# ScalarE copies the queries ahead of a weight split, and the bias table is loaded inside the first projection stage

### What does this kernel compute?

```python
shift, scl, gate = jnp.split(c @ w_ada + b_ada, 3, axis=-1)
h = x * (1 + scl[:, None]) + shift[:, None]
qa, ka, va, za, qb, kvb, gb, zb = jnp.split(h @ w_in, IN_OFFSETS, axis=-1)
...
o_a = dilated_attention(heads(qa, H_A) * qscale, heads(ka, H_A), heads(va, H_A), rel_bias[:, :H_A].T)
...
kc = compress(k_c, cmp_pe[0], cmp_w1[0], cmp_w2[0])     # silu(blocks @ w1) @ w2
vc = compress(v_c, cmp_pe[1], cmp_w1[1], cmp_w2[1])
...
o_b = nsa_attention(q_b, kc, vc, k_s, v_s, k_w, v_w, jax.nn.sigmoid(gb), tbl_b)
...
y = jnp.concatenate([o_a * jax.nn.silu(za), o_b * jax.nn.silu(zb)], axis=-1) @ w_out
return layer_norm(ALPHA * x + (1 + gate[:, None]) * y, ln_g, ln_b)
```

### Which lines change?

It does two things. On SyncE's queue the four transfers of the bias table (512 KB each), which stood behind the last piece of queries, are issued two behind piece `p1` 4 and two behind piece `p1` 5 of the first projection stage. On ScalarE the three query operations are issued ahead of the high split of the first compression piece (`W1[0]`), and the high split of the first value piece (`VA[0]`) moves from between them to behind `keys_hi(5, 5, ka_done, 2)`. The orders of VectorE, GpSimd and TensorE stay.

```diff
+        def bias_half(eng, half):
+            for h0, step, r0 in ((H_A + R_B * half, 1, 0), (half, 2, 4)):
+                src = bass.AP(rows.tensor, h0 * TROW, [[1, OWN], [step * TROW, 4], [1, SEQ]])
+                eng.dma_start(T[OWN * half:OWN * half + OWN, r0:r0 + 4, :], src).then_inc(t_in, 16)
...
                 if n == PLACE["p1", KT - 1]:
                     sp.dma_start(xo, xo_in).then_inc(own_in, 16)
+                if n == PLACE["p1", 4]:
+                    sp.wait_ge(row_out, 16)
+                    bias_half(sp, 0)
+                if n == PLACE["p1", 5]:
+                    bias_half(sp, 1)
                 if n == 8:
                     sp.wait_ge(row_set, 1)
                     sp.dma_start(rows, trow).then_inc(row_out, 16)
 
-            sp.wait_ge(row_out, 16)
-            for half in range(2):
-                for h0, step, r0 in ((H_A + R_B * half, 1, 0), (half, 2, 4)):
-                    src = bass.AP(rows.tensor, h0 * TROW, [[1, OWN], [step * TROW, 4], [1, SEQ]])
-                    sp.dma_start(T[OWN * half:OWN * half + OWN, r0:r0 + 4, :], src).then_inc(t_in, 16)
             sp.dma_start(W2, w2_in.rearrange("v j p d -> p v j d")).then_inc(w2_loaded, 16)
             for n in range(after_q, len(STREAM)):
                 load(n)
...
             keys_hi(4, 4, ka_done, 1)
-            split_hi(W1[0])
             queries_y()
-            split_hi(VA[0])
             queries_hi(0)
             queries_hi(1)
+            split_hi(W1[0])
             keys_hi(5, 5, ka_done, 2)
+            split_hi(VA[0])
             act.wait_ge(gb_done, 1)
```

### Where does the old version spend its time?

One profiled execution on the slowest core, in us unless ns is written; L12 is line 12 of the kernel. 1 busy time (PEld: TensorE's weight loads), 2 busy tenths in 40 slices (PEclk: granted clock), 3 DMA queues, 4 the chain that ended last, 5 costly groups with the idle time before them and its releaser, 6 DMA issues.

```text
span 174.3 us, 2371 instructions; the slowest of 8 cores (169.9 to 174.3 us)
## 1 busy us (share of the span) xinstructions
PE 153.8 (88%) x880; PEld 113.6 (65%) x880; DVE 101.4 (58%) x165; ACT 62.0 (36%) x100; POOL 46.6 (27%) x47
## 2 busy tenths in 40 slices
PE   6969798999999999993399999799699999999950
PEld 5548586888788688422377888578488736556730
DVE  0066566765676586700193473999997960493074
ACT  2234235514551671000645237228053442134300
POOL 6606052112211203400406963807405000000000
PEclk9996999999999999999756999999999999999995
DMA  5999999999989999999429999996499799850001
GB/s 108 258 275 290 320 353 320 265 257 321 367 285 335 329 349 301 179 218 250 198 78 359 274 290 341 289 298 243 134 300 305 244 315 329 264 104 0 4 0 60
DMA packets 14116, 42.75 MB, mean 245 GB/s; under 512 B 2148, under 2 KB 2532, under 8 KB 14104
## 3 DMA queue, kind: packets, MB, share of 16 engines
q1 hardware_dynamic: 13924, 42.49, 80.9%
q10 hardware_dynamic: 180, 0.11, 0.3%
HBM read 42.29 MB, written 0.30 MB: 244 GB/s over the span
## 4 chain that ended last, share of the span: by engine, by line
PE 50%; DMA 24%; DVE 13%; issue 4%; SPq 4%; ACT 3%; DVEq 0%; ACTq 0%
DMA raw<-in_stream 24%; PE ps L864 10%; PE ps L827 6%; PE ps L828 5%; PE ps L829 5%; PE ps L910 4%; PE ps L860 4%; DVE raw_lo L590 4%; PE ps L1138 3%; PE ps L1039 3%; PE ps L983 3%; PE ps L1000 2%; DVE lg L713 2%; SPq L362 2%; DVE c_bc L742 2%
## 5 line engine op out<-in xcount | busy, mean ns | idle before, releaser
L590 DVE TENSOR_TENSOR raw_lo<-raw,w_hi 128x1024 fp32r<-128x1024 f32 x13 | 22.0, 1696 | 25.1 <-ACT w_hi L456 25.1
L456 ACT ACTIVATE w_hi<-raw 128x1024 fp32r<-128x1024 f32 x21 | 21.9, 1052 | 22.3 <-DMA raw<-in_stream 22.3
L417 POOL TENSOR_TENSOR raw_lo<-raw,w_hi 128x1024 fp32r<-128x1024 f32 x8 | 19.8, 2490 | 36.1 <-ACT w_hi L456 36.1
L423 POOL TENSOR_TENSOR h_lo<-h_full,h_hi 128x512 fp32r<-128x512 f32 x8 | 12.7, 1590 | 39.5 <-ACT h_full L511 39.5
L465 ACT ACTIVATE lg<-lg,small 128x512 f32<-128x512 f32 x12 | 8.7, 724 | 29.1 <-DVE small L691 29.1
L691 DVE CUSTOM_DVE_ANT_0 lg<-ps,tb 128x512 f32<-128x512 f32 x12 | 8.2, 687 | 13.8 <-PE ps L829 13.8
L827 PE MATMUL ps<-w_hi,h_hi 128*128 128x512 f32 x32 | 13.2, 411 | 3.1 <-DVE raw_lo L590 3.1
L910 PE MATMUL ps<-raw,ho 128*64 128x512 f32 x64 | 15.4, 603 | 0.0
L511 ACT ACTIVATE h_hi<-raw,small 128x512 fp32r<-128x512 f32 x8 | 6.5, 813 | 22.6 <-DVE small L600 22.6
L864 PE MATMUL ps<-h_hi,w_hi 128*128 128x512 f32 x48 | 13.4, 417 | 0.0
L864 PE MATMUL ps<-h_lo,w_hi 128*128 128x512 f32 x48 | 13.2, 393 | 0.0
(11 more groups left out here) (172 smaller groups left out, 287.0 us busy)
## 6 DMA issues: line engine op xcount, KB each, us to landing
raw<-in_stream SPq DMA_DIRECT2D x70, 512.0 KB, 8.5
raw<-in_stream SPq DMA_DIRECT2D x8, 256.0 KB, 8.2
tb<-bias_rows SPq DMA_DIRECT2D x4, 512.0 KB, 13.5
lg<-in_xo SPq DMA_DIRECT2D x1, 256.0 KB, 5.9
tb<-in_xres SPq DMA_DIRECT2D x1, 256.0 KB, 7.2
tb<-in_ln_g SPq DMA_DIRECT2D x2, 128.0 KB, 5.5
tb<-in_ln_b SPq DMA_DIRECT2D x2, 128.0 KB, 5.4
out<-after_h SPq DMA_DIRECT2D x2, 128.0 KB, 1.8
```

Of the source, the lines that this page charges most:

```text
L417: nc.gpsimd.tensor_tensor(part(1, n), src, part(0, n).bitcast(F32), ALU.subtract).then_inc(lo_pool, 1)
L423: nc.gpsimd.tensor_tensor(hlv[:, k, :], h_full[:, SEQ * (k % 2):SEQ * (k % 2) + SEQ], hhv[:, k, :].bitcast(F32), ALU.subtract).then_inc(hl ...
L456: nc.scalar.activation(part(0, n), src, ACT.Copy).then_inc(hi_set, 1)
L590: nc.vector.tensor_tensor(part(1, n), src, part(0, n).bitcast(F32), ALU.subtract).then_inc(lo_dve, 1)
```

### How fast was the old version?

| | |
|---|---|
| time, median of 2 runs | 178.67 us (178.14 to 179.2) |
| profiled execution | 176.12 us |
| its span (slowest core, core 3) | 174.3 us; all cores 169.9 to 174.3 |
| PE busy | 153.8 us (88%) |
| PEld / DVE / ACT / POOL busy | 113.6 / 101.4 / 62.0 / 46.6 us |
| DMA moved | 42.75 MB, mean 245 GB/s |
| chain that ended last | PE 50%, DMA 24%, DVE 13%, issue 4% |

### Faster or slower?

New time over old: 1.068, so slower.

The change makes the kernel slower: 190.64 us (median, 188.4 to 194.15) against 178.2 us, a ratio of 1.068 with a 95% interval of 1.062 to 1.075. The forecast was 181 us with a range up to 187.

A forecast was written before the change was run, and what follows sets the result against it. TensorE and the DMA were taken to alternate as the bound. -3.3 us for the queries, -1.4 for the clock and +7 for the delayed projection gave 2.3 us more than 178.67, about 181 us, range 174.5 to 187.

The forecast's parts named there:

- 7 us for the delayed projection: First projection stage: loading the 2 MB bias table there delays TensorE by 7 us, none given back before the scores.
- some of it absorbed: Projection stage: pieces already landed absorb some of the table's cost, 7.3 us at 287 GB/s or 10 at 210.
- 3.3 us from the queries: Query transposes to first scores: without ScalarE's wait for the first compression piece, scores start near 88, about 3.3 us sooner.
- a new idle of some 4 us: Ahead of the first scores: TensorE idles some 4 us, since the value piece's splits still precede the low queries.
- 1.4 us back from the clock: TensorE around the scores: the shorter idle costs less granted clock, one to four us back, entered as -1.4.
- The dearest price that the forecast named for the table: Projection stage: 2 MB cost 10 us at 210 GB/s, the rate of the stretch where the bias was loaded.

### Why was the prediction wrong?

**The main cause.** The kernel became 12.4 us slower because the 2 MB bias table, loaded into the saturated projection stage in transfers that write only 64 partitions each, held back the projection's weights: TensorE's plain queries started at 86.0 us instead of 71.3 on the average core, 14.7 us late. With this move alone they started at 84.7 and the kernel took 187.14 us (before beside it 180.68); with the new ScalarE order alone at 72.1, and the time did not change (ratio 0.998, 0.987 to 1.009).

**The step that failed: 7 us for the delayed projection.** The forecast saw the mechanism, a DMA at share 0.96 and a TensorE busy 16.91 of 17 us, and sized the term at 7 us, by the rate of the stage (2 MB at 287 GB/s are 7.3 us), with some of it absorbed. It measured 14.7 us, twice as much. Two things were missed.

First, the table does not move at the stage's rate. Two stretches of core 3 and one of core 5 in the changed kernel, while the table's transfers are on their way (stretch, length, busy PE, PEld, DVE, ACT, POOL; granted clock, DMA share, GB/s):

```profile
31.00:36.00 5.00, 2.28 (x11) 1.68 (x10) 1.29 (x2) 1.46 (x2) 0.00 (x0) 0.87 1.06 149
51.00:58.00 7.00, 7.00 (x26) 5.50 (x25) 1.44 (x3) 1.06 (x1) 1.34 (x1) 0.70 1.08 154
...
44.00:48.00 4.00, 4.00 (x13) 3.42 (x14) 1.81 (x3) 1.56 (x2) 1.27 (x1) 0.50 1.07 205
```

An estimate from these rows: 2.1 MB take 14 us of a full DMA at 150 GB/s and 10 us at 205, not 7. The profile of before held such a stretch already, on core 3, where the table stood behind the queries:

```profile
70.00:72.00 2.00, 2.00 (x11) 1.17 (x11) 1.97 (x4) 0.00 (x0) 1.79 (x3) 1.00 1.04 158
72.00:75.00 3.00, 3.00 (x17) 1.00 (x15) 0.85 (x2) 0.00 (x0) 0.00 (x0) 1.00 1.06 211
```

I read a longer stretch with an average of 210 GB/s and did not ask why a DMA with share 1.09 moved so much less than the 287 GB/s at share 0.96. Part of the cause is the 64 partitions: with rows of the same length from the weight stream in the table's place, the plain queries started at 86.9 us when each transfer wrote 64 partitions, and at 80.2 us when each wrote 128. The times go the same way, 193.13 us (188.94 to 204.72) against 185.17 (184.03 to 185.71). So 6.6 of 15.6 us are the width of the transfers in this pair, and 9.0 us are what 2 MB cost even so. The source made no such difference: with 64 partitions the plain queries started at 86.0 us for the small table itself, at 86.9 for aligned rows of the weights and at 83.7 for rows at shifted addresses; against this last one the width is worth 3.5 us. Each of these starts is the mean of the cores in one execution. The Trainium skill, page "SBUF — State Buffer", section "Door 1: The DMA port swizzle (why [64,N] ≈ [32,N])", states that partitions 0 to 63 are reached by 8 of the 16 ports, with a limit of about 218 GB/s against 436. The trace agrees on the direction: a full DMA moved 205 GB/s in a stretch of core 5, near that limit, and 149 to 154 on core 3, below it; with the wide transfers it moved 267 to 330. The measurement decides the sizes.

Second, little or nothing was absorbed. With half of the table in these places the queries came 6.5 us late, with all of it 14.7. By cores, the plain queries of core 5 came 9.0 us late (72.94 to 81.97), near the 10 us of its rate, and those of core 3 19.7 us (71.51 to 91.19), more than the 14 us of its. TensorE's waits ahead of the projection's steps also cost clock: on one core it waited 4.04 us, the granted clock was 0.50 of full speed in the four microseconds behind that (the lower of its two levels, 1.2 and 2.4 GHz), and six matmuls took 2.76 us instead of 1.55. The size differs between executions: the four kernels that load the whole table there in narrow transfers have the plain queries 12.4 to 15.6 us late.

**The step that held: 3.3 us from the queries.** Removing the wait for the compression piece was to bring the transposes forward by 5.5 us and the scores by 3.3, with a new idle of some 4 us ahead of the scores. (The terms given for it add up to scores at 88.2, a gain of 2.9.) From the plain queries to the scores the changed kernel takes 16.4 us against 18.7, so 2.4 us less (3.2 on core 3), and the new idle measures 4.8 us. The chain behind it was read rightly: VectorE makes the low value piece ahead of the low queries.

But the credit went to the wrong part. The table's move frees the compression piece by itself: moved alone, it brings the same stretch from 18.7 to 11.7 us. The new ScalarE order gives 4.7 of these 7 us away, since it makes the high part of the value piece last, and the low queries wait for it on VectorE. To the second unit's scores the loss is 7.2 us (23.3 against 16.1 from the plain queries), since the clock falls as well. By the times, taken on different occasions, the new order costs less: 3.5 us between the medians (190.64 against 187.14), 2.0 between the lowest (188.4 against 186.38), and 6.0 if each median is set against the kernel before beside it (12.4 and 6.5 us more). I had the numbers for that chain and compared it only with the kernel before, not with the one that has the table early and the old order.

**The step with the wrong sign: 1.4 us back from the clock.** Before, TensorE also idled, 5.5 us, but ahead of the transposes, so part of the slow time fell on small work, and on five of the eight cores the way from the first scores to the second unit's took only 4.5 us (6.1 to 6.3 on the others). Now the idle stands directly ahead of the scores. On core 5 the span from the first to the second unit's scores grew from 4.49 us to 7.18, on the average core from 5.1 to 7.0. So the clock took 1.8 us instead of giving 1.4 back. With the table moved alone the same core has no such idle, and the two scores follow each other in 4.46 us. TensorE on core 5, the first and the second unit's scores before, after, and with the table moved alone:

```profile
91.06 0.50 PE L827 MATMUL ps<-kt,qd_hi 128*128 128x512 f32 x1
95.55 0.40 PE L827 MATMUL ps<-kt,qd_hi 128*128 128x512 f32 x1
...
98.32 0.77 PE L833 MATMUL ps<-kt,qd_hi 128*128 128x512 f32 x1 [4.79 <-issue]
105.50 0.40 PE L833 MATMUL ps<-kt,qd_hi 128*128 128x512 f32 x1
...
95.69 0.47 PE L833 MATMUL ps<-kt,qd_hi 128*128 128x512 f32 x1
100.15 0.40 PE L833 MATMUL ps<-kt,qd_hi 128*128 128x512 f32 x1
```

**The sum as measured.** +14.7 for the projection, -2.35 for the queries and +1.8 for the clock make 14.2 us by the start of the second unit's scores. The mean span of the cores grew by 14.5 us in the profiled executions (172.3 to 186.9), so the stages behind the scores gave nothing back that shows. The medians of the slowest core grew by 12.4: the profiled execution before was a shorter one than the median, that of the changed kernel a longer one. The dearest price that the forecast named for the table was 10 us, at 210 GB/s: with the queries' gain of 3.3 that makes 185.4 us. The range ended at 187, and 14.7 us had no place in it.

**What stays open.** The delay with narrow transfers differs much between the cores (plain queries from 82.0 to 91.2 us), with wide ones little (78.3 to 82.4), and the narrow rate is some 150 GB/s on one core and 205 on another. The runs do not show why. Nor was the table itself tried in wide transfers that use all DMA engines, or a third place for it, outside the projection, with the old ScalarE order.

### What carries over to other kernels?

Price a transfer that is to move into a saturated stage by the DMA time of that transfer, read where it moves now and on more than one core, and not by its bytes at the stage's rate: a full DMA share at low GB/s says that the transfer is slow. Look at the shape of what it writes (here 64 partitions against 128 cost 3.5 to 6.6 us for 2 MB) before moving it. And when a change has two parts, cost each against the kernel that has the other one: one of them may have removed the wait that the second was to remove.

### What did the runs show of the hardware?

Eight transfers that wrote 128 partitions from a source whose outermost step had two entries moved 47 to 56 GB/s, and the kernel took 223.82 us. The Trainium skill, page "DMA: Bandwidth & Descriptors", section "Rules for kernel authors", states that the slowest dimension sets how many DMA engines a transfer uses, so an outermost dimension of two confines it to two at most. The trace agrees: where the DMA moved 47 to 56 GB/s, its share was between one and two tenths, and two of 16 engines are 0.125. A transfer can be shaped well where it writes and badly where it reads.

TensorE's clock fell after a wait of 4.04 us in a stage that is otherwise full, and after 4.79 us ahead of the scores. On core 5 the window that holds the second of these has a granted clock of 0.72 on average, and where the idle is missing, with the table moved alone, 1.00:

```profile
92.00:104.00 12.00, 7.21 (x48) 5.52 (x47) 5.74 (x12) 6.05 (x10) 6.02 (x4) 0.72 0.87 335
```

```profile
92.00:104.00 12.00, 11.85 (x87) 9.80 (x86) 8.41 (x16) 7.09 (x14) 3.62 (x3) 1.00 0.71 233
```
